# Diagonal scores of a chunked scan: products on VectorE, summed by ones on TensorE

**Profile.** The page is one execution under the profiler, slowest core; times in us unless marked ns, Lnnn a source line. Parts: engine busy times, 40 slices in busy tenths (PEclk is TensorE's granted clock), DMA queues, the critical chain, the costliest instruction groups (busy, mean ns, idle before and its releaser), DMA issues.

```text
span 1725.6 us, 31081 instructions
## 1 busy us (share of the span) xinstructions
PE 1655.4 (96%) x13092; PEld 1394.4 (81%) x13092; DVE 942.3 (55%) x1358; ACT 665.4 (39%) x970; POOL 0.2 (0%) x4
## 2 busy tenths in 40 slices
PE   6999999889989998899999999999999999999997
PEld 5787787768777877787688888888878888888886
DVE  7514534653366346657786666666484444544437
ACT  4432327423643273327665444544442220122103
POOL 0000000000000000000000000000000000000000
PEclk8999999999999999999999999999999999999999
DMA  9544325332443256621233222222372221122103
GB/s 369 203 169 141 118 83 186 127 108 93 168 144 118 83 186 203 233 82 57 74 152 110 92 84 97 109 83 89 140 267 109 110 110 55 54 109 110 55 1 122
DMA packets 68990, 216.07 MB, mean 125 GB/s; under 512 B 9104, under 2 KB 19344, under 8 KB 68624
## 3 DMA queue, kind: packets, MB, share of 16 engines
q1 hardware_dynamic: 63840, 193.21, 31.3%
q10 hardware_dynamic: 5040, 21.22, 3.0%
HBM read 148.34 MB, written 66.06 MB: 124 GB/s over the span
## 4 chain that ended last, share of the span: by engine, by line
PE 49%; DVE 1%; DMA 1%; ACT 0%; issue 0%; SPq 0%; DVEq 0%
PE bank L95 16%; PE bank L96 16%; PE bank L97 16%; DMA hid_raw<-hidden 1%; PE bank L1310 0%; DVE hid_lo L1119 0%; PE bank L752 0%; DVE x L1381 0%; DVE y_tok L1409 0%; DMA hidden<-c 0%; SPq L1095 0%; DVE down_lo L1125 0%; DVE c L931 0%; DVE c L933 0%; PE bank L865 0%
## 5 line engine op out<-in xcount | busy, mean ns | idle before, releaser
L95 PE MATMUL bank<-hid_hi,down_lo 128*128 128x512 f32 (+1 forms) x768 | 273.3, 356 | 3.4 <-DVE x L1381 1.7
L96 PE MATMUL bank<-hid_lo,down_hi 128*128 128x512 f32 (+1 forms) x768 | 272.4, 355 | 0.0
L97 PE MATMUL bank<-hid_hi,down_hi 128*128 128x512 f32 (+1 forms) x768 | 271.6, 354 | 0.0
L1381 DVE SCALAR_TENSOR_TENSOR x<-bank,mod,x 128x512 f32<-128x512 f32 (+1 forms) x216 | 142.2, 661 | 222.4 <-PE bank L97 222.3
L95 PE MATMUL bank<-h_lat_hi,in_lo 128*128 128x512 f32 x512 | 210.2, 411 | 5.0 <-DVE h_lat_lo L401 5.0
L97 PE MATMUL bank<-h_lat_hi,in_hi 128*128 128x512 f32 x512 | 202.6, 396 | 0.0
L96 PE MATMUL bank<-h_lat_lo,in_hi 128*128 128x512 f32 x512 | 202.1, 395 | 0.0
L95 PEld LDWEIGHTS bank<-hid_hi,down_lo 128*128 128x128 f32 x768 | 145.2, 189 | 25.9 <-DVE x L1381 3.0
L97 PEld LDWEIGHTS bank<-hid_hi,down_hi 128*128 128x128 f32 x768 | 145.0, 189 | 20.4
L96 PEld LDWEIGHTS bank<-hid_lo,down_hi 128*128 128x128 f32 x768 | 145.2, 189 | 19.9
L1108 ACT ACTIVATE hid_hi<-hid_raw 128x1280 fp32r<-128x1280 f32 x32 | 40.7, 1274 | 299.8 <-DMA hid_raw<-hidden 299.8
(11 more groups left out here) (264 smaller groups left out, 3258.2 us busy)
## 6 DMA issues: line engine op xcount, KB each, us to landing
proj<-mx_stage ACTq DMA_DIRECT2D x32, 640.0 KB, 6.0
hid_raw<-hidden SPq DMA_DIRECT2D x32, 640.0 KB, 7.4
in_raw<-in_w_in SPq DMA_DIRECT2D x32, 512.0 KB, 6.4
mx_ada_raw<-in_w_ada_rest SPq DMA_DIRECT2D x32, 512.0 KB, 4.8
up_raw<-in_w_ff SPq DMA_DIRECT2D x32, 512.0 KB, 4.1
hidden<-c SPq DMA_DIRECT2D x64, 256.0 KB, 2.0
down_raw<-in_w_ff SPq DMA_DIRECT2D x32, 512.0 KB, 6.9
x<-x_scratch SPq DMA_DIRECT2D x16, 640.0 KB, 6.0
```

Of the source, the lines that this page charges most:

```text
L95: nc.tensor.matmul(out, w_lo, x_hi, start=start, stop=False)
L96: nc.tensor.matmul(out, w_hi, x_lo, start=False, stop=False)
L97: return nc.tensor.matmul(out, w_hi, x_hi, start=False, stop=stop)
L1381: nc.vector.scalar_tensor_tensor(xs, self.unit_bank(u)[:, 0:tn], g.m(40 + m, int(b > 0)), xs, ALU.mult, ALU.add).then_inc(self.unit_added[ ...
```

**Old kernel.**

- Median of 3 runs: 1728.88 us (1726.51 to 1732.62)
- Profiled execution, its own time: 1727.56 us
- Span of the profile: 1725.6 us
- TensorE matmul busy (PE): 1655.4 us, 96%
- TensorE weight load busy (PEld, overlaps PE): 1394.4 us, 81%
- VectorE busy (DVE): 942.3 us, 55%
- ScalarE busy (ACT): 665.4 us, 39%
- Granted TensorE clock, mean: 0.984 of full speed
- Chain that ended last: PE 49% of the span, DVE 1%, DMA 1%

**Task.**

```python
def hgrn2_chunkwise(q, logf, v, s0):
    k = -jnp.expm1(logf)
    qc, kc, vc, lf = [a.reshape(B, N, C, H, -1) for a in (q, k, v, logf)]
    b = jnp.cumsum(lf, axis=2)
    rel = b[:, :, :, None] - b[:, :, None, :]
    decay = jnp.where(mask, jnp.exp(jnp.minimum(rel, 0.0)), 0.0)
    attn = jnp.einsum('bnthk,bnshk,bntshk->bnhts', qc, kc, decay)
    o_intra = jnp.einsum('bnhts,bnshv->bnthv', attn, vc)
    ...
```

**Modification.** VectorE multiplies k by q for each direction into new tiles kq0 and kq1, in the turn of unit 19. They lie where the tiles k_tok lie later. In step 0 TensorE takes each chunk of kq (128 features x 128 tokens) as the weights and 32 columns of ones as the moving data; the two directions accumulate. Each row of the result holds the token's sum in all 32 columns, and the mask picks one as before. VectorE no longer waits for the diagonal matmuls before it multiplies q by f in place, but for the products; the wait for the bank stands behind that.

```diff
+        kq = [buf("kq0", row, at_row(9)), buf("kq1", row, at_row(10))]
...
+        kq_ready = sem("kq_ready")
...
                 if step == S_SELF:
                     bk.wait_free(pe, h, ("diag",))
-                    pe.wait_ge(q_ready, h * 2 + 2)
-                    pe.wait_ge(kf_ready, h * 4 + 4)
+                    pe.wait_ge(kq_ready, h * 2 + 2)
                     for c in range(CHUNKS):
-                        for j in range(4):
-                            for d in range(DIRS):
-                                ins = nc.tensor.matmul(
-                                    g.bank[bk.bank(("diag",))][32 * j:32 * j + 32, c * 32:(c + 1) * 32],
-                                    blocks(k[d], c, 32, j), blocks(q[d], c, 32, j), start=(d == 0), stop=(d == 1))
+                        for d in range(DIRS):
+                            ins = nc.tensor.matmul(g.bank[bk.bank(("diag",))][:, c * 32:(c + 1) * 32],
+                                                   kq[d][:, c * P:(c + 1) * P], g.ones[:, 0:32],
+                                                   start=(d == 0), stop=(d == 1))
                     bk.filled(ins, ("diag",))
...
+                if u == 19:
+
+                    for d in range(DIRS):
+                        dve.wait_ge(q_ready, h * 2 + d + 1)
+                        dve.wait_ge(kf_ready, h * 4 + 2 * d + 2)
+                        nc.vector.tensor_tensor(kq[d][:, :], k[d][:, :], q[d][:, :], ALU.mult).then_inc(kq_ready, 1)
...
             def mix(h, step):
                 if step == S_SELF:
-                    bk.wait_full(dve, h, ("diag",))
+                    dve.wait_ge(kq_ready, h * 2 + 2)
                     for d in range(DIRS):
                         dve.wait_ge(kf_ready, h * 4 + 2 * d + 2)
                         nc.vector.tensor_tensor(q[d][:, :], q[d][:, :], f[d][:, :], ALU.mult).then_inc(qk_ready, 1)
+                    bk.wait_full(dve, h, ("diag",))
                     bk.read(nc.vector.tensor_tensor(
```

**Outcome.** The edit cost 0.53% of the run time.

The changed kernel takes 1736.64 us (median of 11 executions, 1729.99 to 1743.62), the kernel before 1728.52 us (11 executions in the same job, 1721.7 to 1732.62). The ratio is 1.0053, with a 95% interval from 1.0036 to 1.007: slower by 8.1 us in the medians.

What follows compares the result with a forecast made beforehand. The prediction took TensorE to bound this stretch: 11.8 us for the new diagonal plus 3 us waiting for products less 7 us of pauses, about 8 us more, giving 1737 us, range 1725 to 1745.

Steps and rivals of the forecast that it cites:

- The time of the block: TensorE's new diagonal, step 0: forty records at 117 ns take 4.7 us, 2.9 us more a head, 11.8 us in all.
- The wait for the products: Before the diagonal, TensorE waits for VectorE about 1.0 us in each of heads 1 to 3, some 3 us; none in head 0.
- VectorE's earlier start on q times f: VectorE, no longer held until the diagonal matmuls end, multiplies sooner but gains nothing, as TensorE is then behind it.
- The pauses: TensorE's unexplained stops in bursts of small matmuls (1.39 us in one diagonal, 4.27 us in the following level): 7 us back.
- waits for instructions: Assumed cause of TensorE's stops within bursts of small matmuls, for which the profile shows nothing; 120 fewer matmul records a head.
- a slower diagonal: In step 0, longer matmuls give the instruction supply time; with fewer records, about 1.7 us a head back, 7 us in all.
- the forecast of a loss: Whole kernel: slower, chance 0.55, by about 8 us; within 0.3% 0.25, faster by over 0.3% 0.20.

**Why the prediction was right.**

The forecast was 1737 us and slower; measured were 1736.64 us. The main cause of the outcome is the new diagonal's time on TensorE: a quarter of the matmuls, but each loads 128 columns of weights instead of 32, and the block went from 1.76 us to 4.65 us a head, 11.6 us in all. TensorE's pauses gave almost as much back, 11.5 us. What is left as the loss is TensorE's waits for VectorE, 2.4 us for the products and 1.9 us more in the levels, and by an estimate some 5 us of half-speed clock. With the products one turn earlier, so that TensorE no longer waits for them, the kernel took 1731.36 us, against 1735.33 us with the products in their place and 1727.93 us for the kernel before in the same job. With float32r products, which leave one record of a matmul in place of two and 2.38 us a head, it took 1715.28 us against 1726.82 us, faster than before: its blocks take 9.1 us less than those of the changed kernel, and pauses and clock went down with them. The products on VectorE alone changed nothing (ratio 0.9996).

Each way of the loss, in us against the kernel before in the same job:

| Kernel | block on TensorE, 4 heads | wait for products | more waits in the levels | pauses | clock | sum | measured |
|---|---|---|---|---|---|---|---|
| changed, second job | +11.6 | +2.4 | +1.9 | -11.7 | +4.9 | +9.1 | +7.4 |
| products one turn earlier | +11.6 | 0 | +2.1 | -11.0 | +1.8 | +4.5 | +3.4 |
| new matmuls on k, no products | +11.6 | 0 | +1.9 | -11.0 | +3.0 | +5.5 | +3.6 |
| float32r products, half the records | +2.5 | +2.4 | +2.1 | -16.7 | -1.6 | -11.3 | -11.5 |
| a tenth of the old diagonal | -5.7 | 0 | +2.1 | -16.8 | -8.6 | -29.0 | -29.4 |
| old matmuls, products added | 0 | 0 | 0 | -2.5 | -0.5 | -3.0 | +0.3 |

The blocks (at full clock), waits and pauses are read from one profile of each kernel, from 118 to 870 us. The waits in the levels are TensorE's waits for the decayed k, in the line that makes the 32 x 32 squares; they come, 1.9 to 2.1 us, in every kernel that has lost the long pauses of the first level, and not with the old matmuls and added products. The clock term is an estimate that no run isolates: one minus the mean granted clock, times the span, averaged over all executions of a kernel, less the same of the kernel before (33.6 us lost in the first job of these, 34.4 in the second). The sums miss the medians by up to 3.3 us; no finer claim is made.

- The time of the block: forecast 117 ns a record from a block of the kernel before that sums by ones, also with 128 columns of weights (40 records, 4.7 us), measured 116 ns and 4.65 us at full clock. Right. The Trainium skill, "TensorE: Matmul & The Clock Gate", section "LDWEIGHTS (loading the stationary operand)", states that a weight load takes its columns divided by 1.2 in ns; for 128 columns that is an estimate of 107 ns by the page. The trace's 116 ns from record to record is near it, but its load records overlap and last 192 ns each in the median.
- The wait for the products: forecast 1.0 us in each of heads 1 to 3 and none in head 0, measured 2.4 us in three waits. Right; with the products one turn earlier the wait vanished and the kernel took 4.0 us less than the changed one in the same job, though the intervals of the two overlap.
- That VectorE's earlier start on q times f gains nothing: it then waited 2.18 us for the diagonal in head 3. Right.
- The pauses: forecast 7 us back, measured 11.5 us (32.6 us before, 21.1 after). The direction was right, the size too small: the five pauses within the old diagonal or in the first level behind it, 16.0 us, went whole, and others grew by 4.5 us. Kernels with the same matmuls have their pauses at the same blocks, though VectorE's work differs: 32.6 and 30.1 us with the old diagonal, 20.9 to 21.6 us in four profiles with the new one. The reading of them as waits for instructions holds in the trace before: every pause of over 1 us that has no releaser ended 1.2 to 1.8 us after a packet of the instruction queue landed. The pause that ended at 671.91 us had its packet landing at 670.55 us. The transfers of the kernel before from 669.5 to 671.0 us (packets, MB, share) have it as the only one of its queue:

```profile
q8 instruction: 1, 0.02, 3.8%
```

- That a slower diagonal gives the supply of instructions time: not borne out. With nine tenths of the old diagonal left out TensorE got no such time, and the pauses fell to 15.8 us, lower than the 21.1 us of the changed kernel. The number of diagonal records a head orders the pauses: 160 gave 32.6 and 30.1 us, 40 gave 20.9 to 21.6, 20 gave 15.9, 16 gave 15.8. No run changed the pace alone, so a share of it stays open. On the supply the Trainium skill, "Runtime: NRT & Kernel Launch", section "Instruction fetch mechanics", says that instructions come in blocks of 16 KiB over a DMA queue and that crossing into the next is mostly hidden. The page of the profile agrees on the block (1.47 MB in 90 packets before; 87 packets after the change). Not all of it is hidden here: the pauses that end behind such packets sum to 32.6 us of TensorE's time.
- What the forecast left out is the granted clock. In the 3.4 us right behind each of the four diagonal blocks the clock stood at 0.50 to 0.62 of full speed, that is mostly 1.2 GHz, in head 0 too, where the kernel before kept 2.4 GHz; in heads 1 and 2 it had fallen before the block ended and stayed at 0.50 for 6.7 us. Over all executions the low clock is estimated to cost some 5 us more than before. With blocks half as long it came behind one of four. The trace before had a sign of this: its sums by ones, 20 loads of 128 columns with one moving column in 2.29 us, were followed by a clock of 0.50 in three heads of four.

So the closeness of the total is in part luck. Two gaps in the sum offset each other: about 4.5 us too little given back by the pauses, against some 5 us of clock (an estimate) and 1.9 us of waits in the levels that were not counted. The block's time and the wait for the products, on which the forecast of a loss rested, were right; but the block's time was all but taken up by the pauses, and without the uncounted clock and waits some 2 us of the loss would be left.

**What to carry to other kernels.**

Do not judge the cost of small matmuls by their number: 80 matmuls with weights 32 columns wide, written to four groups of 32 rows in turn, ran in 1.76 us; 20 with weights 128 columns wide and 32 moving columns took 4.65 us. In the first the load records of about 110 ns came 11 ns apart, some ten open at once; in the second they lasted 192 ns and came 116 ns apart. Where TensorE pauses for no releaser within bursts of tiny matmuls, look whether the pauses end behind packets of the instruction queue; records that go there can be worth more than their own time, as the 29.4 us for nine tenths of the old diagonal show. And ask of each new block on TensorE what the granted clock does within and behind it, and look for a block like it in the trace before.

**What the runs showed of the hardware that was not expected.**

- A block of 40 full weight loads with 32 moving columns, busy throughout in the records, was met by a granted clock of about half speed, from its last part on or right behind it, in all four heads of each kernel with that block, with or without a wait ahead of it; the block of 20 records in one of four, and the sums by ones of the kernel before (20 loads, one moving column) in three of four. What sets these apart stays open.
- The old diagonal's 160 records a head took 7.0 us of TensorE by themselves, but the kernel with a tenth of them was 29.4 us faster: 16.8 us of it are pauses (one profile each), and the clock adds an estimated 8.6 us.
- With float32r operands a matmul of these left one record in place of two, and the block took 2.38 us in place of 4.65.
